# Gate sums by broadcast loads instead of a matmul, masks moved to the 16x16 blocks, and another order of SyncE's queue

## The diff under test

The running sums of the gates of a block's four tiles are made by one more small matmul in the layout (tile and head) x token, copied out by ScalarE (`row`), stored to memory, and loaded for each tile broadcast over all 128 partitions into one of two buffers `cums`. GpSimd's `sums` and the matmul by `ones` go. L gets its decays without a mask: in the substitution the blocks are multiplied by a strict triangular mask of 16x16 first (one more instruction per tile, 32x256). Only the two tiles of a core's own rows keep a mask of 128x128, for the attention, now always on VectorE. In SyncE's queue a weight load stands one unit earlier, the loads of blocks stand at point 1 of the next step, the store and load of U at points 7 and 9 and not both at 6 (up to LATE), and the broadcasts at point 11 (point 2 for a block's first tile).

```diff
@@ substitute
-            eng.tensor_tensor(inv[:, b], ident_b[:], low, ALU.subtract).then_inc(inv_step, 1)
+            eng.tensor_tensor(part[:], low, strict[:], ALU.mult).then_inc(inv_step, 1)
+            eng.wait_ge(inv_step, n + 1)
+            eng.tensor_tensor(inv[:, b], ident_b[:], part[:], ALU.subtract).then_inc(inv_step, 1)
@@ SyncE
-                    if kind == "w" and n + 1 < ALL:
-                        load_w(n + 1)
+                    if kind == "w" and n + W_RAW < ALL:
+                        load_w(n + W_RAW)
...
+            def load_cums(m):
+                b, i = divmod(m, PER_BLOCK)
+                sp.wait_ge(row_stored, 16 * (b + 1))
+                reached(sp, dif_done, m - 1)
+                reached(sp, eg_done, m - 1)
+                reached(sp, qeg_done, own_of(m - 1))
+                src = gate_rows[b][HEADS * i:HEADS * (i + 1)].rearrange("h p -> (h p)").partition_broadcast(P)
+                sp.dma_start(cums[:, m % 2].rearrange("p h f -> p (h f)"), src).then_inc(cums_loaded[m % 2], 16)
...
-                    if i == POINTS // 2:
-                        if m is not None and m > LATE:
+                    late = m is not None and m > LATE
+                    if i == 1 and m is not None and 0 < m <= LATE + 1:
+                        load_blocks(m - 1)
+                    if i == 2 and r % PER_BLOCK == 0 and m is not None:
+                        load_cums(m)
+                    if i == POINTS // 2 and (late or m is None):
+                        if late:
                             store_L(m)
...
+                    elif m is not None and not late and e is not None:
+                        if i == 7:
+                            store_U(e)
+                        elif i == 9:
+                            load_U(e)
+                    if i == POINTS - 1 and m is not None and m + 1 < TILES and (m + 1) % PER_BLOCK:
+                        load_cums(m + 1)
                 if m is not None and m <= LATE:
                     store_L(m)
-                    load_blocks(m)
+                if r < TILES - 1 and (r + 1) % PER_BLOCK == 0:
+                    store_row((r + 1) // PER_BLOCK)
@@ GpSimd
-            def sums(m):
-                reached(pool, turned_done, m)
-                pool.wait_ge(pre, PRE * (m // PER_BLOCK + 1))
-                pool.tensor_tensor(cums[:], each(upto[:]), heads(of(m, GATE)), ALU.mult).then_inc(cums_done, 1)
...
-                    if m <= LATE:
-                        masks(pool, m)
@@ TensorE
+                    pe.matmul(flat(b1)[0:w, P:2 * P], src, upto[:], start=True, stop=True)
...
-                pe.matmul(flat(b3), ones[:], cums[:].rearrange("p h f -> p (h f)"), start=True, stop=True).then_inc(turned_done, 1)
@@ ScalarE
+                    act.activation(row[:], flat(b1)[0:w, P:2 * P], ACT.Copy).then_inc(row_copied, 1)
...
-                act.wait_ge(turned_done, m + 1)
+                act.wait_ge(cums_loaded[m % 2], 16 * (m // 2 + 1))
@@ VectorE
-                if late:
-                    masks(dve, m)
+                if late and own(m):
+                    mask(dve, m)
```

More of the change, by code:

```diff
@@ L148, in projection_plan, with prefix @@
     return units, plan
-def prefix(nc, a, hT, tables, blocks_L, blocks_U, mix):
+def prefix(nc, a, hT, tables, gate_rows, blocks_L, blocks_U, mix):
     BASE = 16
@@ L196, in prefix @@
         scal = s.sb("scal", [P, TILES, 5 * HEADS])
-        ident, ones, upto, below, diag = (s.sb(n, [P, P]) for n in ("ident", "ones", "upto", "below", "diag"))
+        ident, ones, upto, diag = (s.sb(n, [P, P]) for n in ("ident", "ones", "upto", "diag"))
         corner = s.sb("corner", [P, NL, P])
@@ L201, in prefix @@
         half_pi, freq = s.sb("half_pi", [P, 1]), s.sb("freq", [P, 1])
-        cums = s.sb("cums", [P, HEADS, P])
+        row = s.sb("row", [PER_BLOCK * HEADS, P])
+        cums = s.sb("cums", [P, 2, HEADS, P])
         eg_last = s.sb("eg_last", [P, 4, HEADS])
@@ L211, in prefix @@
         dif = s.sb("dif", [P, 2, HEADS, P])
-        dec = s.sb("dec", [P, 2, HEADS, P])
+        dec = s.sb("dec", [P, HEADS, P])
         L = s.sb("L", [P, 2, HEADS, P])
         blk, inv = s.sb("blk", [HEADS * NB, 2, BASE, BASE]), s.sb("inv", [HEADS * NB, 2, BASE, BASE])
-        part = s.sb("part", [HEADS * NB, BASE * BASE // 4])
+        part = s.sb("part", [HEADS * NB, BASE, BASE])
+        strict = s.sb("strict", [HEADS * NB, BASE, BASE])
         u_blk = s.sb("u_blk", [P, 2, HEADS, BASE])
@@ L249, in prefix @@
         rate_done, pre = s.sem("rate_done"), s.sem("pre")
-        cums_done = s.sem("cums_done")
+        row_copied, row_stored = s.sem("row_copied"), s.sem("row_stored")
+        cums_loaded = [s.sem(f"cums_loaded{n}") for n in range(2)]
         k_turned, q_turned, turned_done = s.sem("k_turned"), s.sem("q_turned"), s.sem("turned_done")
@@ L255, in prefix @@
         vb_done, kdec_done, qd_done = (s.sem(n) for n in ("vb_done", "kdec_done", "qd_done"))
-        masked, masked_q = s.sem("masked"), s.sem("masked_q")
+        masked_q = s.sem("masked_q")
         gram_k_done, gram_q_done = s.sem("gram_k_done"), s.sem("gram_q_done")
@@ L271, in prefix @@
         solve_ps = [solve0, solve1]
-        N_MASKS = 1 + 2 + 2 * NL + 2 + 1
-        N_CONSTS = 8
-        INV = 1 + 2 * (BASE - 2)
+        N_MASKS = 1 + 1 + 2 * NL + 2 + 2
+        N_CONSTS = 9
+        INV = 2 + 2 * (BASE - 2)
         LAST_STEP = TILES + 3
@@ L355, in substitute, with mask @@
                 row = inv[:, b, 0:k, k:k + 1].broadcast_to(shape)
-                to = part[:, 0:shape[1] * shape[2]].rearrange("p (j i) -> p j i", j=k)
+                to = part[:].rearrange("p j i -> p (j i)")[:, 0:shape[1] * shape[2]].rearrange("p (j i) -> p j i", j=k)
                 rest = inv[:, b, 0:k, k + 1:]
-                eng.wait_ge(inv_step, n + 2 * k - 1)
+                eng.wait_ge(inv_step, n + 2 * k)
                 eng.tensor_tensor(to, by, row, ALU.mult).then_inc(inv_step, 1)
-                eng.wait_ge(inv_step, n + 2 * k)
+                eng.wait_ge(inv_step, n + 2 * k + 1)
                 eng.tensor_tensor(rest, rest, to, ALU.subtract).then_inc(inv_step, 1)
-        def masks(eng, m):
+        def mask(eng, m):
             eng.wait_ge(dec_done, m + 1)
[L366 to L370, removed]
+            reached(eng, attn_done, own_of(m))
+            eng.tensor_tensor(dec[:], dif[:, m % 2], each(upto[:]), ALU.mult).then_inc(masked_q, 1)
         @block.sync
@@ L405, in along, with store_row @@
                         store(n)
+            def store_row(b):
+                sp.wait_ge(row_copied, b + 1)
+                sp.dma_start(gate_rows[b], row[:]).then_inc(row_stored, 16)
+            def load_cums(m):
[6 more added lines that the diff above has]
+                sp.dma_start(cums[:, m % 2].rearrange("p h f -> p (h f)"), src).then_inc(cums_loaded[m % 2], 16)
             def store_L(m):
@@ L447, in _ @@
             load_w(3)
+            load_w(4)
             for n in range(KD, KD + X_RAW):
@@ L492, in _ @@
             pool.memset(ident_b[:], 0.0).then_inc(const_sem, 1)
+            pool.memset(strict[:], 1.0).then_inc(const_sem, 1)
             pool.memset(half_pi[:], float(np.pi / 2)).then_inc(const_sem, 1)
@@ L496, in _ @@
             put(upto[:], ones[:], ALU.is_ge, 0.0, 0, [[1, P]], -1)
-            put(below[:], ones[:], ALU.is_gt, 0.0, 0, [[-1, P]], 1)
             for l, size in enumerate(LEVELS):
@@ L506, in _ @@
             put(ident_b[:], ident_b[:], ALU.not_equal, 1.0, 0, [[1, BASE], [-1, BASE]], 0)
+            put(strict[:], strict[:], ALU.is_gt, 0.0, 0, [[-1, BASE], [1, BASE]], 0)
             assert n_put[0] == N_MASKS
@@ L545, in _ @@
             for r, m, e, n, t in steps():
-                if m is not None:
-                    sums(m)
                 if e is not None:
@@ L603, in p_turn @@
                 pe.wait_ge(pre, PRE * (b + 1) + (2 if i == PER_BLOCK - 1 and b + 1 < BLOCKS else 0))
+                pe.wait_ge(row_copied, b + 1)
                 reached(pe, ssq_done, m)
@@ L621, in p_turn_v @@
                 for h in range(HEADS):
[L622 to L625, removed]
-                pe.matmul(flat(b3), ones[:], cums[:].rearrange("p h f -> p (h f)"), start=True, stop=True).then_inc(turned_done, 1)
+                    op = pe.transpose(b2[:, h], value(m, h), ident[:])
+                op.then_inc(turned_done, 1)
             def p_gram_k(m):
@@ L633, in p_gram_k @@
                 else:
-                    pe.wait_ge(eg_done, m + 1)
-                    pe.wait_ge(dif_done, m + 1)
+                    reached(pe, L_done, m)
                 for h in range(HEADS):
@@ L640, in p_gram_q @@
             def p_gram_q(m):
-                pe.wait_ge(eg_done, m + 1)
-                pe.wait_ge(qeg_done, own_of(m + 1))
-                pe.wait_ge(dif_done, m + 1)
+                reached(pe, L_done, m)
+                reached(pe, attn_done, own_of(m))
                 for h in range(HEADS):
```

(22 more changed lines are left out.)

## What the kernel has to compute

```python
h = x @ w_in
q, k, v, z, b, a, c_q, c_kv, k_r = jnp.split(h, IN_SPLITS, axis=-1)
qkv = jax.nn.silu(causal_dwconv(jnp.concatenate([q, k, v], -1), conv_w))
...
g = -jnp.exp(a_log) * jax.nn.softplus(a + dt_bias)
...
g = jnp.cumsum(chunks(g), axis=-1)
decay = jnp.exp(jnp.where(tri_incl, g[..., :, None] - g[..., None, :], -jnp.inf))
lower = jnp.where(tri_strict, jnp.einsum('nbhid,nbhjd->nbhij', k_beta, k) * decay, 0.0)
sol = lax.linalg.triangular_solve(lower + jnp.eye(CHUNK), rhs, left_side=True, lower=True, unit_diagonal=True)
attn = jnp.where(tri_incl, jnp.einsum('nbhid,nbhjd->nbhij', q, k) * decay, 0.0)
```

## The kernel as it stood

| | us |
|---|---|
| time, median of 3 runs | 1041.51 (1038.38 to 1041.59) |
| the profiled execution | 1038.43 |
| its span on the slowest core, core 5 | 1036.7 |
| TensorE busy in it | 902.8 (87%) |
| VectorE busy | 639.2 (62%) |
| ScalarE busy | 481.7 (46%) |
| GpSimd busy | 273.5 (26%) |

### Profiler output for the unedited kernel

The page is one execution under the profiler, slowest core; times in us unless marked ns, Lnnn a source line. Parts: engine busy times, 40 slices in busy tenths (PEclk is TensorE's granted clock), DMA queues, the critical chain, the costliest instruction groups (busy, mean ns, idle before and its releaser), DMA issues. The chain is left out here.

```text
span 1036.7 us, 15343 instructions; the slowest of 8 cores (1025.0 to 1036.7 us)
## 1 busy us (share of the span) xinstructions
PE 902.8 (87%) x5434; PEld 774.8 (75%) x5434; DVE 639.2 (62%) x1251; ACT 481.7 (46%) x1037; POOL 273.5 (26%) x572
## 2 busy tenths in 40 slices
PE   5997959989999999999945657799879899999986
PEld 4786748778878888888932535688868899998875
DVE  4783668577876796778536673444437855555473
ACT  4474635555565555654146352332335644444331
POOL 4800464255544554575301230000000000000001
PEclk9998979999999999979956667999999999999999
DMA  7346122531232222322017303000009566666601
GB/s 210 113 118 180 53 56 75 166 98 55 77 116 86 75 75 50 104 61 78 6 30 196 94 1 143 1 1 1 1 3 332 184 185 182 197 210 188 198 21 41
DMA packets 53947, 105.11 MB, mean 101 GB/s; under 512 B 22508, under 2 KB 23788, under 8 KB 53488
## 3 DMA queue, kind: packets, MB, share of 16 engines
q1 hardware_dynamic: 53872, 104.13, 33.3%
HBM read 94.28 MB, written 9.83 MB: 100 GB/s over the span
## 5 line engine op out<-in xcount | busy, mean ns | idle before, releaser
L569 PE MATMUL pre_h<-pre_x_hi,pre_w_lo 128*128 128x512 f32 (+1 forms) x440 | 185.9, 423 | 19.1 <-DVE pre_w_lo L1019 10.7
L571 PE MATMUL pre_h<-pre_x_hi,pre_w_hi 128*128 128x512 f32 (+1 forms) x440 | 166.0, 377 | 0.0
L570 PE MATMUL pre_h<-pre_x_lo,pre_w_hi 128*128 128x512 f32 (+1 forms) x440 | 165.3, 376 | 0.0
L2296 DVE TENSOR_TENSOR tail_w_lo<-early_w_raw,tail_w_hi 128x1024 fp32r<-128x1024 f32 x84 | 101.6, 1223 | 60.9 <-ACT tail_w_hi L2215 60.9
L2215 ACT ACTIVATE tail_w_hi<-early_w_raw 128x1024 fp32r<-128x1024 f32 x84 | 87.6, 1056 | 58.1 <-PE tail_low_ps L2157 29.7
L569 PEld LDWEIGHTS pre_h<-pre_x_hi,pre_w_lo 128*128 128x128 f32 x440 | 85.3, 194 | 38.0 <-DVE pre_w_lo L1019 11.5
L1019 DVE TENSOR_TENSOR pre_w_lo<-pre_w_raw,pre_w_hi 128x1024 fp32r<-128x1024 f32 x55 | 73.0, 1329 | 64.5 <-ACT pre_w_hi L795 64.5
L2155 PE MATMUL tail_low_ps<-tail_xT_hi,tail_w_lo 128*128 128x256 f32 x352 | 100.5, 285 | 1.2 <-DVE tail_xT_lo L2349 1.2
L2156 PE MATMUL tail_low_ps<-tail_xT_lo,tail_w_hi 128*128 128x256 f32 x352 | 100.3, 285 | 0.0
L2157 PE MATMUL tail_low_ps<-tail_xT_hi,tail_w_hi 128*128 128x256 f32 x352 | 100.3, 285 | 0.0
L571 PEld LDWEIGHTS pre_h<-pre_x_hi,pre_w_hi 128*128 128x128 f32 x440 | 85.0, 193 | 15.6
(11 more groups left out here) (344 smaller groups left out, 2064.0 us busy)
## 6 DMA issues: line engine op xcount, KB each, us to landing
early_w_raw<-w_tail SPq DMA_DIRECT2D x84, 512.0 KB, 4.2
pre_w_raw<-w_in SPq DMA_DIRECT2D x55, 512.0 KB, 4.4
pre_x_raw<-xT SPq DMA_DIRECT2D x32, 256.0 KB, 5.7
scratch_blocks_L<-pre_L SPq DMA_DIRECT2D x12, 256.0 KB, 2.4
scratch_hT<-pre_lat_out SPq DMA_DIRECT2D x8, 256.0 KB, 6.0
lat_kv<-scratch_hT SPq DMA_DIRECT2D x4, 512.0 KB, 7.9
tail_affine<-affine SPq DMA_DIRECT2D x2, 1024.0 KB, 9.2
lat_w_raw<-w_uq SPq DMA_DIRECT2D x3, 512.0 KB, 7.3
```

What stands on the lines that cost most here:

```text
L569: pe.matmul(acc, w_lo[:, slot, ws], x_hi[:, k, cols], start=(k == 0), stop=False)
L570: pe.matmul(acc, w_hi[:, slot, ws], x_lo[:, k, cols], start=False, stop=False)
L571: op = pe.matmul(acc, w_hi[:, slot, ws], x_hi[:, k, cols], start=False, stop=(k == KD - 1))
L2296: dve.tensor_tensor(w_lo[:, u % RING], w_raw[:, u % RAW], w_hi[:, u % RING].bitcast(F32), ALU.subtract).then_inc(w_lo_done, 1)
```

## Measured

The kernel now needs 4.5% more time.

The kernel became slower: 1086.53 us (median of four runs, 1084.98 to 1090.4) against 1040.65 us, a ratio of 1.0451 with an interval of 1.0427 to 1.0475, so 46 us more. The profiled execution took 1090.4 us; its slowest core, core 7, had a span of 1088.7 us. Beside it stands core 7 of the kernel before with 1033.5 us.

A forecast was written before the change was run, and what follows sets the result against it. TensorE was taken to bound the changed stage. 15 us off its queue plus 3 for loads minus 8 for the loop gave about 10 us off 1041.5: 1031 us, between 1017 and 1045; faster 0.66, same 0.14, slower 0.20.

The forecast's parts named there:

- TensorE bounds the stage, and taking the matmul by ones away saves 15 us: Changed stage, TensorE busy 59.53 of 60 us: 16.4 us of passes with `ones` go, about 1 us of matmuls comes.
- The weight and x loads no longer queue behind the block loads, 3 us: Projection's first matmuls: of the 8.6 us they wait, mostly for the low part of x, 3 us were counted as saved.
- The loop has hardly any slack, and 8 us are taken back for it: Diagonal-block loop: U due by 248.4, spread near 248.5; longer substitution and perhaps later block loads cost 8 us over 12 steps.
- The strongest way to the other side: Diagonal-block loop binds every step; mask and later block loads make 12 steps about 0.7 us longer, 1050 us; slower given 0.20.
- The mask over the blocks costs about 0.9 us a tile: Substitution on GpSimd: the added mask over the blocks was to lengthen it by about 0.9 us.

## Looking back

### Why the prediction was wrong

The main cause of the 46 us is the loop that inverts the diagonal blocks: L stored, blocks loaded, substitution on GpSimd, U stored, loaded and spread. It used to fit into a pipeline step, with U landing 2.7 us before it was needed, and now in most steps U comes last. On core 7 it took 27.3 us from L to the spread of U before and 35.8 us after, and VectorE's wait for U rose from 2.6 to 62.4 us. By the middle values the larger part is the new order of SyncE's queue: put into the kernel before by itself it made it 3.24% slower (2.27 to 4.21%), 34 us; and putting the weight loads alone back at their old place in the changed kernel took 26 of the 46 us off again. The broadcasts, the block mask and the dropped matmul, with the queue in its old order, still left the kernel 20 us slower (7 to 34).

- *TensorE bounds the stage, and taking the matmul by ones away saves 15 us.* This step failed. With three quarters of it left out for 14 tiles and nothing else changed, 9.0 us of busy time went and the time fell by 0.21% (0.11 to 0.32%), 2 us. A busy share of 99%, 59.53 of 60 us, was taken for a bound. Perfetto Trace Analysis of the Trainium skill (Identifying the Most-Contended Engine) says that matmul busy share is not a good measure of how close a kernel is to its roofline, because pipelined instructions look smaller in a trace. Here too the busy share misled: less than a quarter of the time taken away came back. What else holds the steps was not found.
- *The weight and x loads no longer queue behind the block loads, 3 us.* This went the other way. The projection's first matmuls waited 25.4 us in the whole span after the change and 18.7 before, both on core 7. A weight load a unit earlier finds its buffer still in use: it waits in SyncE's order for VectorE (178 us in all, 32 before on the same core), and what stands behind it waits too.
- *The loop has hardly any slack, and 8 us are taken back for it.* That the loop could eat the gain was right, but the working erred both ways. The slack was larger than read: U's store and load were counted as two hops of up to 3.2 us, and in the turn that was read they took 1.5 and 1.8, so U landed 1.8 us before its spread and not 0.1 (2.6 on the mean of tiles 1 to 11 on that core). And what was added to the loop was far larger than the 8 us in all: 8.5 us a turn. The term counted 0.9 us of mask and perhaps later blocks. The traces show 4.4 us more until L's store is issued, 3.1 more from there to the block loads (1.8 of them the store's later landing), and 1.5 more in the substitution. The first of these was not seen at all: the text had the block loads behind weight loads, but not L's own store. It stands at the end of a step behind a weight load, which waits for VectorE's instruction after the spread, and behind U's store. That makes the queue part of the loop, and a late U delays the next L's store.
- *The strongest way to the other side: the loop binds in every step, 0.7 us longer, 1050 us.* The direction is what came, and the size was missed: U came last in 8 of 11 steps on core 7, and a step took 3.8 us more (27.45 to 31.26 us). By tile 12 L was 45.8 us late on that core, and the last three tiles, which have an order of their own, added 11.4; on the median of the eight cores the two are 39 and 8 us.
- *The mask over the blocks costs about 0.9 us a tile.* It took 1.04 us. With the queue in its old order and the broadcasts late in it, the kernel was 1.25% slower than before with the mask and 0.40% without it, so it is worth about 9 us of time.

Putting back the order, moving the broadcasts behind the block loads and leaving the mask out brought the ratio from 1.0451 over 1.0195 and 1.0125 to 1.0040. What keeps that last kernel from being faster was not isolated; its trace shows ScalarE waiting 21.5 us for weights (9.6 before, on the same core), and a loop 0.6 us longer on the median of the eight cores. U still landed 2.2 us before its spread on that core, so the loop is not what held most of its steps.

### What to carry to other kernels

A DMA queue that an engine works through in order carries every wait it meets to all that stands behind it: before a load is moved ahead, look at what its own wait is for, whether that comes in time, and whether something on a loop is queued behind it. A round trip that must fit into a step of a pipeline has to be added up hop by hop from the timeline, with the queues it passes, before work is taken off the engine that looks busy. And test whether a busy engine is the bound by taking a part of its work away alone, before building a change on it.

### What the runs showed of the hardware

TensorE's waits also came with a lower clock. From 180 to 420 us the granted clock was 1.00 on core 7 before, with 234.1 us of that time busy, and 0.94 after, with 213.1 us busy; so a part of the stretch ran at the lower of its two levels, 1.2 and not 2.4 GHz. One such fall after, in the trace of core 7: TensorE was busy 2.6 of 10 us, the clock fell in that stretch, and it stayed down in the next, in which TensorE was busy throughout (the first two numbers are TensorE's, the third from the end is the clock):

```profile
200.00:210.00 10.00, 2.61 (x17) 1.95 (x15) 0.76 (x2) 1.59 (x3) 0.22 (x1) 0.78 0.70 190
210.00:220.00 10.00, 10.00 (x46) 8.84 (x46) 5.88 (x14) 8.21 (x19) 0.00 (x0) 0.70 0.59 150
```

The matmul of the solve that waits for U took 310 ns on the mean where it took 276 before. How much of the 46 us that is was not isolated.

L's store of 256 KB landed 2.5 us after its issue in the median before and 4.6 us after (core 7). It took 4.5 us with the new order alone, where no broadcast exists, and 2.8 us in the run with old order, late broadcasts and no mask (core 1). The landing goes with what is issued just ahead, and the kernel before shows this by itself. Of its 88 stores of tiles 1 to 11 on the eight cores, the 24 that had another large transfer (weights, x or projected rows) issued less than 1.5 us ahead took 4.3 us in the median, and the 54 with none in the last 3 us took 2.1. In the changed kernel all 88 had one less than 1.5 us ahead, 64 of them a broadcast, and took 4.4 us. DMA: Bandwidth & Descriptors of the Trainium skill (Two DMAs through the same engine are not ordered) says that within one queue of one DMA engine descriptors start in order; the later landing behind a large transfer agrees with that, at 4.3 against 2.1 us.
